# A decoder trunk's input projection: three token-major tiles before, sixteen feature-major chunks after

**Profile.** One profiled execution on the slowest core, in us unless ns is written; L12 is line 12 of the kernel. 1 busy time (PEld: TensorE's weight loads), 2 busy tenths in 40 slices (PEclk: granted clock), 3 DMA queues, 4 the chain that ended last, 5 costly groups with the idle time before them and its releaser, 6 DMA issues.

```text
span 1403.7 us, 24480 instructions
## 1 busy us (share of the span) xinstructions
PE 1263.8 (90%) x9662; PEld 1118.5 (80%) x9662; DVE 855.9 (61%) x1675; ACT 535.3 (38%) x792; POOL 106.0 (8%) x160
## 2 busy tenths in 40 slices
PE   6999997999778899999989999979977779999993
PEld 5999997766455689999989999966645558999993
DVE  3666656674655676555587665577464656755453
ACT  3333334441334454334463333354233334433331
POOL 9000001002000020000040000010100002000001
PEclk9999999899779999999999999999987799999997
DMA  7667658436053345545755766663422515355540
GB/s 262 212 208 242 187 166 275 143 107 211 11 165 77 120 130 171 180 143 167 232 184 183 251 200 185 206 225 135 144 76 90 152 61 179 122 180 161 165 124 31
DMA packets 254829, 226.79 MB, mean 162 GB/s; under 512 B 12628, under 2 KB 234946, under 8 KB 254594
## 3 DMA queue, kind: packets, MB, share of 16 engines
q1 hardware_dynamic: 250530, 220.79, 49.5%
q0 software_dynamic: 4192, 4.53, 1.0%
HBM read 221.42 MB, written 3.86 MB: 160 GB/s over the span
## 4 chain that ended last, share of the span: by engine, by line
PE 77%; DVE 14%; ACT 4%; POOL 2%; issue 2%; DMA 0%; DVEq 0%; ACTq 0%; POOLq 0%
PE bank L781 20%; PE bank L783 20%; PE bank L782 20%; PE bank L657 9%; DVE w_low L1524 3%; PE bank L934 3%; PE bank L995 1%; ACT x L1247 1%; POOL cmp_w L575 1%; PE bank L1045 1%; DVE bc_pages L1992 1%; DVE bc_pages L2009 1%; DVE rstd L1895 1%; ACT x_high L1249 1%; POOL ring L562 1%
## 5 line engine op out<-in xcount | busy, mean ns | idle before, releaser
L781 PE MATMUL bank<-x_high,w_low 128*128 128x264 f32 x1312 | 379.9, 290 | 22.0 <-DVE w_low L1524 6.6
L1524 DVE TENSOR_TENSOR w_low<-weights,w_high 128x2048 fp32r<-128x2048 f32 (+1 forms) x172 | 350.0, 2054 | 75.4 <-ACT w_high L1214 60.0
L783 PE MATMUL bank<-x_high,w_high 128*128 128x264 f32 x1312 | 377.6, 288 | 0.0
L782 PE MATMUL bank<-raw_high,w_high 128*128 128x264 f32 x1312 | 375.9, 286 | 0.0
L781 PEld LDWEIGHTS bank<-x_high,w_low 128*128 128x128 f32 x1312 | 251.0, 191 | 36.5 <-issue 21.9
L782 PEld LDWEIGHTS bank<-raw_high,w_high 128*128 128x128 f32 x1312 | 249.3, 190 | 0.0
L783 PEld LDWEIGHTS bank<-x_high,w_high 128*128 128x128 f32 x1312 | 249.3, 190 | 0.0
L781 PE MATMUL bank<-hidden_high,w_low 128*128 128x264 f32 x704 | 200.2, 284 | 0.0
L783 PE MATMUL bank<-hidden_high,w_high 128*128 128x264 f32 x704 | 200.1, 284 | 0.0
L782 PE MATMUL bank<-hidden_low,w_high 128*128 128x264 f32 x704 | 199.5, 283 | 0.0
L1214 ACT ACTIVATE w_high<-weights 128x1408 fp32r<-128x1408 f32 (+1 forms) x96 | 148.6, 1591 | 14.7 <-PE bank L783 14.7
(11 more groups left out here) (338 smaller groups left out, 1774.3 us busy)
## 6 DMA issues: line engine op xcount, KB each, us to landing
weights<-in_ffn_wg_dram SPq DMA_DIRECT2D x44, 1024.0 KB, 5.2
weights<-in_ffn_wu_dram SPq DMA_DIRECT2D x44, 1024.0 KB, 7.5
weights<-in_ffn_wd_dram SPq DMA_DIRECT2D x64, 704.0 KB, 5.5
weights<-in_w_in_dram SPq DMA_DIRECT2D x20, 1024.0 KB, 6.3
bc_pages<-in_cache_bc_kv_dram SPq DMA_DIRECT2D x128, 128.0 KB, 2.5
ring<-in_cache_bs_kv_dram SPq DMA_DIRECT2D x96, 128.0 KB, 2.7
ring<-in_cache_bw_kv_dram SPq DMA_DIRECT2D x12, 512.0 KB, 4.0
weights<-in_cache_bs_kv_dram SPq DMA_DIRECT2D x32, 128.0 KB, 2.2
```

The lines of the kernel that those rows point to most:

```text
L781: mm(out, w_low, v_high, start=start, stop=False)
L782: mm(out, w_high, v_low, start=False, stop=False)
L783: return mm(out, w_high, v_high, start=False, stop=stop)
L1524: tt(low(k, half), raw(k, half), high(k, half).bitcast(F32), ALU.subtract).then_inc(low_done, 1)
```

**Timings so far.**

| what | value |
|---|---|
| median of 3 runs | 1413.51 us (1409.77 to 1414.98) |
| the profiled execution's own time | 1405.45 us |
| its span | 1403.7 us |
| TensorE busy in products | 1263.8 us, 90% of the span |
| VectorE busy | 855.9 us, 61% |
| ScalarE busy | 535.3 us, 38% |
| the chain that ended last | TensorE 77%, VectorE 14%, ScalarE 4% |
| mean granted TensorE clock | 0.954 |

**Reference program.**

```python
IN_SPLITS = (A_WIDTH, A_WIDTH, A_WIDTH, B_WIDTH, B_KV_WIDTH, ..., 3 * B_HEADS, C_WIDTH, C_WIDTH)   # 256, 256, 256, 512, 6 x 128, 24, 256, 256

def rope(x, pos):
    half = HEAD_DIM // 2                    # 32
    freq = ROPE_THETA ** (-jnp.arange(half, dtype=jnp.float32) / half)
    ang = pos.astype(jnp.float32)[:, None] * freq[None, :]
    cos = jnp.cos(ang)[:, None, :]
    sin = jnp.sin(ang)[:, None, :]
    x1 = x[..., :half].astype(jnp.float32)
    x2 = x[..., half:].astype(jnp.float32)
    return jnp.concatenate([x1 * cos - x2 * sin, x2 * cos + x1 * sin], -1).astype(x.dtype)

def token_mixing(h, pos, lp, past):
    ...
    (aq, ak, av, bq, bck, bcv, bsk, bsv, bwk, bwv, bg, cx, cg) = jnp.split(h @ lp['w_in'], offs, axis=-1)
    qa = rope(heads(aq, A_HEADS), pos)
    kva_new = jnp.stack([rope(heads(ak, A_HEADS), pos), heads(av, A_HEADS)], 2)
    qb = rope(heads(bq, B_HEADS), pos).reshape(n_b, t, B_KV_HEADS, B_GROUP, HEAD_DIM)
    kvc_new = ...; kvs_new = ...; kvw_new = ...      # rotated key, plain value, for three branches
    gates = jax.nn.sigmoid((bg + lp['b_gate']).astype(jnp.float32)).reshape(n_b, t, B_KV_HEADS, B_GROUP, 3)
    ...                                              # attention A and B, recurrence C, output projection
```

**Patch.** All 2048 columns are now projected feature-major, in 16 chunks of 128 columns by 264 tokens, with the weight as the stationary operand. ScalarE copies each chunk from its bank. For the 11 chunks that are rotated, a f32 product with a permutation matrix swaps the halves of each head across partitions, and VectorE multiplies by cosines, multiplies the swapped copy by sines, and adds. The ten chunks whose rows are outputs or attention values are transposed to token-major form, three transposes each, between later chunks. The gates are made early, by the three products of rounded parts and a sigmoid on ScalarE; the compressed keys are made at chunk 13. Key tiles of the caches are spread over the steps, one at a time. The cosine and sine tables are transposed once, at the start. In the attention, the four B pairs of a query block now come before the A pair. The order of the projected columns and of two cache loads changes, and one cache load now waits until the second weight group is split.

The diff, cut to its core:

```diff
-AQ, AK, AV, BQ, BC, BS, BW = 0, 256, 512, 768, 1280, 1536, 1792
+AK, AV, BC, BS, BW, ROWS_W = 0, 256, 512, 768, 1024, 1280
+WIN_COLS = (((C_COL, C_COL + 512),), ((512, 768), (1280, 1536)), ((768, 1280),), ((1536, 2048),), ((0, 512),))
+CHUNKS = 16
+AV0, AV1, BCK, BCV, BQ0, BSK, BSV, BWK, BWV, AQ0, AK0 = 0, 1, 2, 3, 4, 8, 9, 10, 11, 12, 14
+TURNED = {BCK: None, BQ0: 4, BQ0 + 1: 5, BQ0 + 2: 6, BQ0 + 3: 7, BSK: 8, BWK: 9, AQ0: 0, AQ0 + 1: 1, AK0: 2, AK0 + 1: 3}
+ROW_COL = {AV0: AV, AV1: AV + P, BCK: BC, BCV: BC + P, BSK: BS, BSV: BS + P, BWK: BW, BWV: BW + P, AK0: AK, AK0 + 1: AK + P}
+ROPES, ROWS = len(TURNED), len(ROW_COL)
+TAIL = CHUNKS + 3
...
+        unturned = carve(3 * TOK).rearrange("p (c t) -> p c t", c=3)
+        sines = carve(2 * TOK).rearrange("p (c t) -> p c t", c=2)
+        bc_keys = carve(TOK)
+        half_swap = carve(P)
...
-                for g in range(4):
-                    k = WIN_USE + 1 + g
-                    for t in range(3):
-                        r, col, _ = rows_of(t)
-                        out = bank_v()
-                        for c in range(KC):
-                            last = product(out[0:r, :], mix_x_high[:, c, col], mix_x_low[:, c, col],
-                                           *parts_of(k, c, slice(0, 512)), c == 0, c == KC - 1)
-                        last.then_inc(v_full, 1)
-                        if g >= 2:
-                            early = 6 * (g - 2) + 2 * t
-                            key_tiles(l, early // 4, (early % 4, early % 4 + 1))
-                    if g == 0:
+                for n in range(TAIL):
+                    if n < CHUNKS:
+                        in_chunk(l, n)
+                    if n - 1 in TURNED:
+                        swap_halves(l, n - 1)
+                    for c in rows_at(n):
+                        row_tile(l, c)
+                    if n == 2:
+                        gate_columns(l)
+                    if n in (3, 4):
                         pe.wait_ge(lru_w_in, 16 * 8 * (l + 1))
                         pe.wait_ge(xc_ready, l + 1)
-                        for c in range(2):
-                            for i in range(2):
-                                out = bank_a()
-                                mm(out[:, 0:TOK], lru_w[:, c * 2 + i, :], xc[:, c, :], start=True, stop=True)\
-                                    .then_inc(a_full, 1)
-                    if g == 2:
+                        for i in range(2):
+                            out = bank_a()
+                            mm(out[:, 0:TOK], lru_w[:, (n - 3) * 2 + i, :], xc[:, n - 3, :], start=True, stop=True)\
+                                .then_inc(a_full, 1)
+                    if n == 6:
+                        gate_rows(l)
...
+                    if n == 13:
+                        prompt_start(l)
+                    if 5 <= n < 5 + 4 * EARLY:
+                        key_tiles(l, (n - 5) // 4, ((n - 5) % 4,))
                 keys(l, 3)
-                pe.wait_ge(tok_ready, 12 * (l + 1))
-                for n, col_t in enumerate((AQ, AQ + P, AK, AK + P, BQ, BQ + P, BQ + 2 * P, BQ + 3 * P, BS, BW)):
-                    out = bank_v() if n % 2 else bank_a()
-                    for t in range(3):
-                        r, col, src = rows_of(t)
-                        last = nc.tensor.transpose(out[:, col], src[:, col_t:col_t + P], ident[0:r, 0:r])
-                    last.then_inc(v_full if n % 2 else a_full, 1)
-                feats_tiles[:] = made.now(a_full), made.now("v tiles")
-                gate_columns(l)
-                prompt_start(l)
+                pe.wait_ge(rope_ready, ROPES * (l + 1))
+                pe.wait_ge(unturned_ready, CHUNKS * (l + 1))
+                pe.wait_ge(swap_free, ROPES * (l + 1))
                 sample_start(l, 0)
-                gate_rows(l)
...
+            def in_chunk(l, n):
+                k, m = WIN_USE + 1 + n // 4, n % 4
+                done = l * CHUNKS + n
+                if done >= 2:
+                    pe.wait_ge(unturned_ready, done - 1)
+                out = banks[4 + n % 2]
+                for c in range(KC):
+                    half, i = c // 4, c % 4
+                    if i == 0:
+                        pe.wait_ge(low_done, halves_before(l, k) + half + 1)
+                    wh, wl = (w(k, half).rearrange("p (c n) -> p c n", c=4)[:, i, :] for w in (high, low))
+                    last = product(out[:, 0:TOK], wh[:, m * P:(m + 1) * P], wl[:, m * P:(m + 1) * P],
+                                   x_high[:, c, :], mix_x_low[:, c, :], c == 0, c == KC - 1)
+                last.then_inc(proj_full, 1)
+            def swap_halves(l, n):
+                nth = l * ROPES + ropes_to(n)
+                pe.wait_ge(unturned_ready, l * CHUNKS + n + 1)
+                pe.wait_ge(swap_made, l + 1)
+                if nth > 2:
+                    pe.wait_ge(swap_free, nth - 2)
+                mm(banks[6 + nth % 2][:, 0:TOK], half_swap, unturned[:, n % 3, :], start=True, stop=True).then_inc(swap_full, 1)
+            def row_tile(l, n):
+                out = bank_v()
+                if n in TURNED:
+                    pe.wait_ge(rope_ready, l * ROPES + ropes_to(n))
+                    src = rope_out(n)
+                else:
+                    pe.wait_ge(unturned_ready, l * CHUNKS + n + 1)
+                    src = unturned[:, n % 3, :]
+                for t in range(3):
+                    r, col = rows_of(t)
+                    last = nc.tensor.transpose(out[0:r, t * P:(t + 1) * P], src[:, col], ident)
+                last.then_inc(rows_full, 1)
             def gate_columns(l):
-                pe.wait_ge(gate_w_in, 16 * (l + 1))
-                pe.wait_ge(x_restored, l + 1)
+                pe.wait_ge(gw_low_done, l + 1)
                 out = bank_a()
                 for c in range(KC):
-                    last = mm(out[0:N_GATES, 0:TOK], gate_w[:, c, :], x[:, c, :], start=(c == 0), stop=(c == KC - 1))
+                    last = product(out[0:N_GATES, 0:TOK], gw_high[:, c, :], gw_low[:, c, :], x_high[:, c, :], mix_x_low[:, c, :],
+                                   c == 0, c == KC - 1)
...
+                for n in range(CHUNKS + 1):
+                    if n < CHUNKS:
+                        act.wait_ge(proj_full, l * CHUNKS + n + 1)
+                        unturned_free(l, n - 3)
+                        go(unturned[:, n % 3, :], banks[4 + n % 2][:, 0:TOK], ACT.Copy).then_inc(unturned_ready, 1)
+                    if n % 4 < 2 and n < 12:
+                        if n % 4 == 0:
+                            act.wait_ge(*used(l, WIN_USE + n // 4))
+                        split_high(WIN_USE + 2 + n // 4, landed_value(l, WIN_USE + 2 + n // 4), (n % 4,))
+                    if n == 2:
                         ps = bank_a()
+                        go(gates_t, ps[0:N_GATES, 0:TOK], ACT.Sigmoid, bias=gate_bias[:, l:l + 1]).then_inc(a_free, 1)
+                    if n in (3, 4):
+                        c = n - 3
+                        for i, dst in enumerate((lru_r, lru_i)):
+                            ps = bank_a()
+                            go(dst[:, c, :], ps[:, 0:TOK], ACT.Sigmoid,
+                               bias=params[:, l, 66 + 2 * i + c:67 + 2 * i + c]).then_inc(a_free, 1)
...
+                    if 5 <= n < 5 + 4 * EARLY:
+                        key_tile(l, (n - 5) // 4, (n - 5) % 4)
                 keys(l, 3)
-                for n in range(0, 10, 2):
-                    if n == 2:
-                        act.wait_ge(x_restored, l + 1)
-                    ps = bank_a()
-                    go(feats[:, n, :], ps[:, 0:TOK], ACT.Copy).then_inc(a_free, 1)
-                gate_exp(l)
...
-            def rope(ps, col, heads, dst, t, r):
-                cos = table_of("cos", r)[:, t * HD:(t + 1) * HD].unsqueeze(1)
-                sin = table_of("sin", r)[:, t * HD:(t + 1) * HD].unsqueeze(1)
-                src = ps[0:r, col:col + heads * HD].rearrange("p (h d) -> p h d", h=heads)
-                t1 = rope_t[0:r, 0, 0:heads * HD].rearrange("p (h d) -> p h d", h=heads)
-                t2 = rope_t[0:r, 1, 0:heads * HD].rearrange("p (h d) -> p h d", h=heads)
-                hf = HD // 2
-                tt(t1, src, cos.to_broadcast([r, heads, HD]), ALU.mult)
-                tt(t2[:, :, 0:hf], src[:, :, hf:HD], sin[:, :, 0:hf].to_broadcast([r, heads, hf]), ALU.mult)
-                step(tt(t2[:, :, hf:HD], src[:, :, 0:hf], sin[:, :, hf:HD].to_broadcast([r, heads, hf]), ALU.mult))
-                return tt(dst, t1, t2, ALU.add)
+            def rope(l, n):
+                nth = l * ROPES + ropes_to(n)
+                dve.wait_ge(unturned_ready, l * CHUNKS + n + 1)
+                tt(rope_out(n), unturned[:, n % 3, :], cos_f[:, :], ALU.mult).then_inc(cos_ready, 1)
+                dve.wait_ge(swap_full, nth)
+                sine, dst = sines[:, nth % 2, :], rope_out(n)
```

(181 more changed lines are left out.)

105 lines of the change are left out of this document (45 added, 60 removed).

**After the run.** New time over old: 0.9718, so faster.

The changed kernel takes 1372.99 us (median of 4 runs, 1371.95 to 1373.98) against 1413.37 us before: 40.4 us less, a ratio of 0.9718 with a 95% interval of 0.9697 to 0.9738. The profiled execution took 1372.48 us, with a span of 1370.7 us.

The account below looks back on a forecast made before the run. TensorE was taken to set the pace where the change acts. Per layer 18.7 - 4.4 + 7 - 5 = 16.3 us, 33 us in two layers, gave 1381 us, between 1362 and 1401 us.

Parts of the forecast that it names:

- Products: Projection: 288 products of 512 columns (64.8 us) become 384 of 264 columns (46.1 us), removing 18.7 us per layer.
- Swaps: Projection: 11 added f32 permutation products of 264 columns, at 0.40 us each, cost 4.4 us per layer.
- The serial end: End of the stage: features, gates and compressed keys made one after another; removing that stretch saves 7 us per layer.
- Stalls in the new projection: Projection: the handover around the recurrence should hold TensorE for about 5 us per layer.
- The strongest way to the other side: Projection: rotation and eviction chains hold each of 32 chunks 1.9 us longer, 61 us in all, 1432 us; slower had 0.09.
- The rival: End of the stage: no longer serial, it brings the gain, while the projection has slack; no chance given.

**Why the prediction was right.**

The cause is the number of columns that TensorE moves in the projection. A product there costs by its moving columns, whatever the number of tokens held still: before, a product for the tile of 8 sample tokens took 0.232 us, as long as one for a tile of 128. With all 264 tokens as the moving side, a layer moves 101,376 columns instead of 147,456. When 128 columns were added to seven eighths of the new products, and nothing else was changed back, the kernel took 1412.9 us: 39.9 us more than the changed kernel and the same as before the change (ratio 1.000, 0.999 to 1.001). That it comes out so exactly at the time of before is chance: the swaps, which that run keeps, cost about what the rest of the change brings.

The prediction was 1381 us, 33 us less; measured were 1373.0 us, 40.4 us less. Its steps:

- **Products, 18.7 us per layer.** Right, and a little small: 19.8 us. Both paces were read as starts per 20 us, 0.225 us per product of 512 columns and 0.120 us per one of 264; the durations in the trace overlap, and their sums, 114 against 110 us, would have shown hardly a gain. But the stretch for the 0.225 us also held products of 264 columns and the records of the recurrence. By themselves, 72 products of 512 columns took 16.69 us, 0.2318 us each, and the new ones start every 0.1225 us, so 66.8 us became 47.0 us. The section "Back-to-back issue gap" of the page "TensorE: Matmul & The Clock Gate" of the Trainium skill gives N / 2.4 + 2.5 ns for an isolated product of N columns, by estimate 112.5 ns for 264 and 216 ns for 512; the 122.5 and 231.8 ns here are 9 and 7% above it. The same section gives 131 ns for a stream of products of 512 columns; no run here comes near that.
- **Swaps, minus 4.4 us per layer.** The size was off: an f32 product is two records in the trace, so the 0.40 us of one record is not its price. With every swap issued twice the kernel took 10.4 us more, 0.47 us each or 5.2 us per layer. The section "TensorE Precision Notes" of the page "FP8 and Floating Point Precision" of the Trainium skill says that true FP32 takes four passes; 0.47 us against 0.1225 us for the same columns in rounded form, 3.8 times, agrees.
- **The serial end, 7 us per layer.** Right in kind, and too large as far as two parts put back show it: gates and compressed keys moved back to the end cost 1.5 us per layer, hardly clear of noise, and feature transposes with the restored sum 2.6 us, together 4.1 us. Most of that work only changes place, or hides behind other waits of the end.
- **Stalls in the new projection, minus 5 us per layer.** This step failed. The handover around the recurrence was to hold TensorE; in the trace it waits for nothing there. In all it is idle for 0.9 us of the 69.0 us, in either layer, less than the 1.9 us before. In the program, chunks alternate between two banks and three copies, the rotation runs a step behind and its rows two steps further, and VectorE is busy for 43 to 44 us of the 69; that this is why no stall came is argued, since no run took a bank or a copy away. The strongest way to the other side, 1.9 us more for each chunk, did not come about either.

So the prediction was right in its main term, and some of its closeness is luck. Per layer the products gave 1.1 us more than forecast and the stalls 6.0 us less against it, while the swaps cost 0.8 us more and the parts of the end that were put back gave 2.9 us less. The two sides offset each other in part, and 6.8 us in two layers is left, of the 7.4 us by which the gain was missed.

With these measured terms, 19.8 - 5.2 + 4.1 + 1.0 = 19.7 us per layer, 39.4 us in two against 40.4 us measured. That it closes so well does not prove each term, as parts put back alone need not add up. No run put back the order of the attention pairs, of the key tiles or of the cache loads, nor the gate product in f32, whose starts take 3.7 us of the end before and 3.0 us of the new projection in rounded parts. The prediction also left out the cosine and sine tables: their 24 transposes at the start take 1.5 us of TensorE, from 170.66 to 172.12 us.

The rival, that the end of the stage is the source, looked good in the traces: the end lost 11.3 and 9.9 us, the projection only 9.1 and 8.9 us. It fell because with gates and compressed keys back at the end the end grew to 23.2 us and yet the kernel only by 3.0 us: the projection had become 6 us shorter. And with the columns added back the end stayed at 16.2 us, and the gain was gone.

The columns alone, without the new form, are worth less. With the sample tile of the kernel before cut to an eighth of its products (the sample rows then hold partial sums), 39 us of TensorE's time fell away and the kernel gained 25.1 us: TensorE then waited for VectorE's handling of the tiles, 4.2 us at the longest, and was idle for 6.8 us of the projection. The rotation of feature chunks, three passes of 264 columns each, left it idle for 0.9 us.

**What to carry to other kernels.**

When one side of a product is short (8 rows here), put it on the side that streams and joins the rest, not in a stationary tile of its own; then count moving columns, not products or multiplications. Take the pace from starts per time in a stretch where the engine is never idle and does nothing else, since durations of pipelined products overlap, and take an f32 product as all of its records. When work moves from a serial end into a busy stage, the two windows mix: put one part back before crediting either.

**What the runs showed of the hardware.**

Three widths of rounded product lie on one line: 0.1225 us apart with 264 moving columns, 0.179 us with 392, 0.2318 us with 512, which is 0.441 ns per column and some 6 ns on top, whether the product holds 8 or 128 tokens still (512 columns), or 24 or 128 weight columns (264). Transposing on TensorE is cheap beside the products: the 30 row transposes stand between chunks, and three of them put the products behind them back by 0.33 us (0.45 us from 930.13 to 930.58 us, less one product); TensorE waited 0.6 us for the rotation in front of one of them in a whole layer.

More surprising is how far the time goes with the granted clock (1.00 is 2.4 GHz; a mean below it has some of the stretch at 1.2 GHz): 20 runs of the kernel before had spans from 1405.2 us at a clock of 0.953 to 1413.6 us at 0.942. A single profiled execution can therefore hide or add 8 us, a fifth of this gain. In the experiment with the shortened tile the waits also came with a lower clock, 0.95 in a projection that had 1.00 before, and 0.77 instead of 0.82 in the stretch after it.
